# The softmax of a six-head attention, head by head instead of all heads at once

### What is the reference?

```python
s = einsum(qb, kb)                      # q and k are RMS-normed, q is times 64 ** -0.5
s = jnp.where(valid, s + bias, NEG_INF)
m = jnp.max(s, axis=-1, keepdims=True)
p = jnp.where(valid, jnp.exp(s - m), 0.0)
l = jnp.sum(p, axis=-1)
o = einsum(p, vb) / l[..., None]
...
y = y * jax.nn.sigmoid(y @ w_glu + b_glu)             # the state-space half
mix = jnp.concatenate([ssm, attn], axis=-1) @ w_out
```

### What was edited?

The scores come out negated: the factor of q has a minus sign, and so has the bias table made on the host. So the minimum is the bias that the exponential needs, and the multiplication by -1 is gone; the exponential has scale -1. VectorE now takes one head after the other: bias added, drain, two reductions. ScalarE starts on a head when its minimum is there. VectorE then scales head by head, and copies the turned head hh-1 behind the scaling of head hh. TensorE's wait for the probabilities is moved into its loop over heads, one count per head.

```diff
-            pe.wait_ge(prob_ready, 1)
             pe.wait_ge(ypre_ready, CHW)
             pe.wait_ge(qkv_copied, 6)
             for hh in range(HEADS):
+                pe.wait_ge(prob_ready, hh + 1)
                 if hh >= 3:
                     pe.wait_ge(pT_copied, hh - 2)
...
-                dve.tensor_scalar(rs[:, :, 0:HEADS], rs[:, :, 0:HEADS], HD ** -0.5, None, ALU.mult)
+                dve.tensor_scalar(rs[:, :, 0:HEADS], rs[:, :, 0:HEADS], -HD ** -0.5, None, ALU.mult)
...
-            def score_added():
-
-                dve.wait_ge(ld_att, 32)
-                for hh in range(HEADS):
-                    dve.wait_ge(score_done, hh + 1)
-                    dve.tensor_tensor(prob[:, hh, :], bank[(4, 5, 6, 7, 1, 3)[hh]][:, 0:P + SEQ], prob[:, hh, :], ALU.add
-                                      ).then_inc(score_copied, 1)
-
             cols = ((0, P), (P, P + SEQ))
 
-            def largest():
-
+            def smallest(hh):
+
+                if hh == 0:
+                    dve.wait_ge(ld_att, 32)
+                dve.wait_ge(score_done, hh + 1)
+                dve.tensor_tensor(prob[:, hh, :], bank[(4, 5, 6, 7, 1, 3)[hh]][:, 0:P + SEQ], prob[:, hh, :], ALU.add
+                                  ).then_inc(score_copied, 1)
+                dve.drain()
                 for t, (a, b) in enumerate(cols):
-                    dve.tensor_reduce(nmax[:, t, :], prob[:, :, a:b], AX.X, ALU.max)
-                dve.drain()
-                dve.tensor_scalar(nmax, nmax, -1.0, None, ALU.mult).then_inc(max_ready, 1)
+                    last = dve.tensor_reduce(nmax[:, t, hh:hh + 1], prob[:, hh, a:b], AX.X, ALU.min)
+                last.then_inc(max_ready, 1)
+
+            def normed(hh):
+
+                dve.wait_ge(exp_done, 2 * hh + 2)
+                dve.reciprocal(lsum[:, :, hh:hh + 1], lsum[:, :, hh:hh + 1])
+                dve.drain()
+                for t, (a, b) in enumerate(cols):
+                    last = dve.tensor_scalar(prob[:, hh, a:b], prob[:, hh, a:b], lsum[:, t, hh:hh + 1], None, ALU.mult)
+                last.then_inc(prob_ready, 1)
+
+            def prob_turned(hh):
+
+                dve.wait_ge(pT_done, hh + 1)
+                dve.tensor_copy(probT[:, hh, :], bank[hh % 3][:, 0:P + SEQ]).then_inc(pT_copied, 1)
...
-            score_added()
-            dve.drain()
-            largest()
-
-            dve.wait_ge(exp_done, 2 * HEADS)
-            dve.reciprocal(lsum, lsum)
-            dve.drain()
-            for t, (a, b) in enumerate(cols):
-                last = dve.tensor_tensor(prob[:, :, a:b], prob[:, :, a:b],
-                                         lsum[:, t, :].unsqueeze(2).to_broadcast([P, HEADS, b - a]), ALU.mult)
-            last.then_inc(prob_ready, 1)
             for hh in range(HEADS):
-                dve.wait_ge(pT_done, hh + 1)
-                dve.tensor_copy(probT[:, hh, :], bank[hh % 3][:, 0:P + SEQ]).then_inc(pT_copied, 1)
+                smallest(hh)
+            for hh in range(HEADS):
+                normed(hh)
+                if hh > 0:
+                    prob_turned(hh - 1)
+            prob_turned(HEADS - 1)
...
-            act.wait_ge(max_ready, 1)
             for hh in range(HEADS):
+                act.wait_ge(max_ready, hh + 1)
                 for t, (a, b) in enumerate(((0, P), (P, P + SEQ))):
                     n = t * HEADS + hh
-                    act.activation(prob[:, hh, a:b], prob[:, hh, a:b], ACT.Exp, bias=att_s[:, 48 + n:49 + n],
+                    act.activation(prob[:, hh, a:b], prob[:, hh, a:b], ACT.Exp, scale=-1.0, bias=att_s[:, 48 + n:49 + n],
                                    accum_out=att_s[:, 60 + n:61 + n]).then_inc(exp_done, 1)
...
-        full = np.where(n > 0, -slope * diff + np.log(np.maximum(n, 1)), NEG).astype(np.float32)
+        full = np.where(n > 0, slope * diff - np.log(np.maximum(n, 1)), -NEG).astype(np.float32)
```

### Where does the old version spend its time?

One profiled execution on the slowest core, in us unless ns is written; L12 is line 12 of the kernel. 1 busy time (PEld: TensorE's weight loads), 2 busy tenths in 40 slices (PEclk: granted clock), 3 DMA queues, 4 the chain that ended last, 5 costly groups with the idle time before them and its releaser, 6 DMA issues.

```text
span 1178.9 us, 20612 instructions
## 1 busy us (share of the span) xinstructions
PE 892.6 (76%) x9332; PEld 541.2 (46%) x9332; DVE 212.9 (18%) x488; ACT 142.9 (12%) x331; POOL 55.1 (5%) x35
## 2 busy tenths in 40 slices
PE   8878989676666666665689999978766568667675
PEld 6646566343333333332358865644433334334333
DVE  7994231000000000000022225100000000000000
ACT  5235021000000000000020002100000000000001
POOL 3770000000000000000000000000000000000000
PEclk9998999897988888888799999988889886987878
DMA  9336679999999999999999544999999999999997
GB/s 351 126 144 281 289 294 420 424 420 424 422 424 420 423 423 423 424 422 423 420 387 389 228 190 167 394 422 421 422 424 422 421 422 422 423 424 422 422 423 290
DMA packets 62509, 440.07 MB, mean 373 GB/s; under 512 B 6480, under 2 KB 8528, under 8 KB 21584
## 3 DMA queue, kind: packets, MB, share of 16 engines
q1 hardware_dynamic: 62416, 438.67, 90.1%
HBM read 437.60 MB, written 1.05 MB: 372 GB/s over the span
## 4 chain that ended last, share of the span: by engine, by line
SPq 59%; PE 21%; DMA 9%; DVE 2%; issue 1%; ACT 1%; DVEq 0%
SPq L317 48%; SPq L324 10%; DMA ring<-in_w_expert_up 8%; PE psum L845 6%; PE psum L516 3%; PE psum L468 2%; DMA ring<-in_w_in_conv 2%; PE psum L560 1%; PE psum L500 1%; PE psum L822 1%; PE psum L862 1%; PE psum L536 1%; PE psum L458 1%; ACT stage L1527 0%; DVE ring L1280 0%
## 5 line engine op out<-in xcount | busy, mean ns | idle before, releaser
L516 PE MATMUL psum<-ring,keep 128*32 128x256 f32 x4096 | 325.2, 474 | 242.8 <-issue 122.7
L516 PEld LDWEIGHTS psum<-ring,keep 128*32 128x32 f32 x4096 | 156.4, 131 | 399.2 <-issue 206.5
L1022 DVE TENSOR_TENSOR stage<-stage,psum 128x128 f32<-128x128 f32 x64 | 18.4, 288 | 757.1 <-ACT stage L1399 757.1
L560 PE MATMUL psum<-ring,keep 128*32 128x256 f32 x1536 | 92.8, 382 | 1.3 <-ACT keep L1404 1.3
L845 PE MATMUL psum<-keep,ring 128*128 128x256 f32 x384 | 83.7, 380 | 4.1 <-DMA ring<-in_w_in_conv 2.5
L1399 ACT ACTIVATE stage<-psum 128x128 f32<-128x128 f32 x64 | 17.7, 277 | 561.6 <-PE psum L516 561.6
L845 PEld LDWEIGHTS psum<-keep,ring 128*128 128x128 f32 x384 | 72.7, 190 | 14.7 <-DMA ring<-in_w_in_conv 3.1
L536 PE MATMUL psum<-stage,keep 32*128 32x256 f32 x1024 | 75.8, 411 | 1.0 <-ACT stage L1410 1.0
L500 PEld LDWEIGHTS psum<-keep 128*128 128x128 f32 x512 | 61.5, 197 | 15.5 <-issue 15.5
L500 PE MATMUL psum<-keep 128*128 128x128 f32 x512 | 67.2, 286 | 0.7 <-DVE keep L1004 0.7
L560 PEld LDWEIGHTS psum<-ring,keep 128*32 128x32 f32 x1536 | 45.4, 109 | 41.4 <-issue 17.0
(11 more groups left out here) (226 smaller groups left out, 591.6 us busy)
## 6 DMA issues: line engine op xcount, KB each, us to landing
ring<-in_w_expert_gate SPq DMA_DIRECT2D x128, 1024.0 KB, 30.4
ring<-in_w_expert_up SPq DMA_DIRECT2D x128, 1024.0 KB, 31.2
ring<-in_w_expert_down SPq DMA_DIRECT2D x48, 2048.0 KB, 32.0
stage<-in_w_expert_down SPq DMA_DIRECT2D x14, 2048.0 KB, 31.9
ring<-in_w_in_conv SPq DMA_DIRECT2D x6, 2048.0 KB, 20.6
ring<-in_w_in_even SPq DMA_DIRECT2D x2, 2048.0 KB, 13.4
ring<-in_w_out_even SPq DMA_DIRECT2D x2, 2048.0 KB, 10.1
stage<-in_w_expert_down SPq DMA_DIRECT2D x8, 512.0 KB, 24.9
```

Source lines behind the costliest of these rows:

```text
L516: last = pe.matmul(bank[0][c * CAP:(c + 1) * CAP, 0:256], x[:, k, :], both[:, k, :, c * P:(c + 1) * P], start=(k == 0), stop=(k == KD - 1))
L560: last = pe.matmul(bank[3][c * CAP:(c + 1) * CAP, 0:256], turned[b][:, f * CAP:(f + 1) * CAP], d[:, f * D + c * 256:f * D + c * 256 + 256] ...
```

### What were the times without the change?

| what | value |
|---|---|
| time, median of 3 (lowest to highest) | 1181.73 us (1180.9 to 1183.3) |
| the profiled execution: its time, its span | 1180.95 us, 1178.9 us |
| TensorE matmul busy | 892.6 us, 76% |
| VectorE busy | 212.9 us, 18% |
| ScalarE busy | 142.9 us, 12% |
| read from HBM | 437.60 MB, 372 GB/s over the span |
| mean granted TensorE clock | 0.888 |

### What did the forecast say?

The prediction took TensorE to bound the kernel where the change acts. A last copy 4.9 us later, including the GLU's 3.5, and perhaps 1 us of clock led to 1187.0 us, 8 times in 10 between 1183.8 and 1190.5.

### Faster or slower?

Slower: a run takes 0.65% more time than it did.

| kernel | median (range), runs | ratio to before, 95% interval |
|---|---|---|
| before | 1182.51 us (1180.9 to 1184.26), 4 | 1 |
| changed | 1190.93 us (1187.85 to 1193.19), 4 | 1.0065 (1.0044 to 1.0085) |

The change makes the kernel slower by 0.65%, 7.7 us of 1182.51; the two medians lie 8.4 us apart. The profiled executions took 1187.85 us against 1180.95, their spans are 1185.8 against 1178.9 us: 6.9 us to account for.

The account below looks back on a forecast made before the run.

Parts of the forecast that it names:

- Held banks: Score adds free the first five GLU matmuls' banks; at about 1.25 us per head, the GLU ends 3.5 us later.
- Scaling behind the GLU: Four heads scaled after the GLU, about 0.8 us each, alternating with 0.54 us copies; last copy ends 4.9 us later.
- Clock: TensorE's new idle patches may cost it clock, perhaps 1 us.
- Passing on: TensorE's delay ahead of the experts: a later expert start moves the whole weight stream, so the delay is passed on.
- The way to faster: Reductions leave the GLU alone, scaling ends before it: 1.95 us wait goes, time 1179.8 us; chance of over 0.2% faster 0.05.
- The waits: TensorE's delay at the held banks and behind the scaling together: the last copy ends near 120.6 us, 4.9 us later.

### Why was the prediction right in direction and short in size?

The main cause: TensorE, which bounds this stretch, is made to wait by the order of VectorE's program, once at the banks of the first GLU matmuls and once at the turns. Counted from the first score add, the last turned head is copied out after 22.11 us instead of 18.07. With both orders undone and all head-by-head instructions kept, the kernel took 1180.39 us, ratio 0.9982 (0.9966 to 0.9999), where the changed one took 1190.93. Each order was also undone alone: with all adds first it took 1186.53 us, with all scaling ahead of the copies 1184.38 us. A second part is clock: with the changed kernel's idle patches filled by matmuls on constants, and VectorE untouched, it took 1186.58 us instead of 1189.83, still 3.0 us above the kernel before at its side (1183.62).

- **Held banks: right.** The step was that a head takes VectorE 1.25 us where the add alone took 0.48, so the fifth GLU matmul waits and the GLU ends 3.5 us later. Measured: 1.17 us per head, and the GLU ends 15.78 us behind the first add instead of 12.31, 3.47 later. With the adds alone put first again, the GLU was back at 11.06 us and the kernel took 1186.53 us.
- **Scaling behind the GLU: right mechanism, somewhat too large.** The step was four scalings of 0.8 us that alternate with copies, and a last copy 4.9 us later. Measured: a cycle of 1.17 us, not 1.35, and a last copy 4.04 us later from the first add. But this order is dearer than the last copy shows. Putting all scaling ahead of the copies won 6.6 us with the adds left interleaved (1190.93 to 1184.38 us) and 6.1 us with the adds first (1186.53 to 1180.39 us). With the adds first, the last copy came 3.4 us earlier by the profiles, and the products with v, at a granted clock of 1.00, took 1.86 us less. That makes 5.3 of the 6.1 us. It is more than the change had brought, since the kernel before waited 1.95 us for its scaled heads and this one does not wait.
- **Clock: the term that was mis-sized.** The step was that TensorE's "new idle patches may cost it clock, perhaps 1 us", a size that came from no row. Beyond the 4.0 us of the later last copy, 3.7 of the 7.7 us of loss remain. The changed kernel was profiled twice; against the kernel before, stretches at half clock (a granted clock near 0.5, 1.2 GHz) add 3.1 us in one profile and 5.0 us in the other. The places are GLU matmuls at a granted clock of 0.57 in one execution (10.88 instead of 9.33 us for 42 records), routing and first gather of layer 0 (1.47 and 1.80 us) and first gather of layer 1 (1.63 us in both). The products with v are no part of it: they ran partly at half clock in the changed kernel (3.93 and 3.68 us from the last copy to the output projection) but in the kernel before as well (4.21 us). So the 3.25 us that filled patches won are not all the price of the change; the kernel before had slow products to win back too. Half-clock stretches in routing and gather also came in a kernel with 5.1 us of busy matmuls ahead of the GLU and no patches there, so they are not shown to be the change's work.

  The Trainium skill, "TensorE: Matmul & The Clock Gate", section "HAM oscillation — how this bites in real kernels", says that waits between short batches of matmuls put the array back to its lower clock, in an example where each wait is longer than the batch before it. The traces agree in direction, with shorter waits: in one of two profiles of the changed kernel the clock of 0.57 followed patches of 0.47 to 1.64 us, and with the patches filled the granted clock stayed at 1.00 from 96 to 134 us. So the order of VectorE's work also sets TensorE's speed.
- **Passing on: right.** The step was that a later expert start moves the whole weight stream. From the end of the first gather to the projection of layer 1 it took 453.27 us before and 453.61 us after, with the start 4.87 us later; a second profile of the changed kernel had 453.05 us.
- **The way to faster was a matter of order, and its number came out close by luck.** It needed the GLU untouched and the scaling done before its end, and was put at 1179.8 us, for the saved wait of 1.95 us alone. The kernel with both orders undone is just that and took 1180.39 us. But its output projection started 4.5 us earlier, since the products with v stayed at full clock (2.28 instead of 4.21 us), and a first gather of layer 1 at half clock took 1.63 us of that back.

In sum 5.3 us of loss were forecast (1187.0 after 1181.73), although the two sizes named for it, 4.9 and 1 us, make 5.9. The ratio gives 7.7 us of loss: on the 1181.73 us from which the forecast set out that is 1189.4 us, inside the range of 1183.8 to 1190.5, while the median of 1190.93 us lies 0.4 us above it. The waits were 0.9 us too large, the clock 2.7 us too small, so the two errors partly cancel.

What stays open is what decides, from one execution to the next, whether a half-clock stretch falls on the GLU, the routing or a gather. For routing and gather of layer 0 the eight profiles give a hint and no proof. In the two kernels whose output projection started first (115.38 and 119.90 us) it took 43.45 and 43.14 us from there to the end of the gather; in the six profiles where it started between 120.81 and 125.62 us it took 44.55 to 44.94 us. A later start as such, and not the patches, may be what brings the slow stretch. Also open is the last part of what putting the scaling first won, 0.9 us with the adds first and about 1.8 us without.

### What carries over to other kernels?

Before a stage is made finer, ask which of its steps release something to the bounding engine, here the adds that free PSUM banks, and let those run first in a block; then do the rest piece by piece. An in-order engine must not be made to stand at a late event (the copy of a turned head) while work that is ready (four scalings) lies behind it in its program. And count a gap in TensorE's work twice: as the wait, and as the clock that may be lost after it. Here the products with v, behind turns with gaps, took 3.68 to 4.21 us, and 2.27 or 2.28 us without gaps.

### What did the runs show of the hardware that was not expected?

- A longer but busy path can cost much less than its length: 5.1 us of matmuls on constants ahead of the GLU moved the output projection by 0.91 us only, and the time by 1.8 us (1184.73 after 1182.97). The kernel before lost 1.95 us to a wait and then ran the products with v at half clock (4.21 us from the last copy to the output projection); with TensorE busy that took 2.28 us.
- The same program draws different clocks. In two profiles of the changed kernel the GLU's last 42 records took 9.33 and 10.88 us, and its ten timed runs span 1187.66 to 1193.74 us.
- Splitting two reductions of VectorE into twelve of the same total width cost 3.21 instead of 2.61 us, 0.06 us for each of the ten more. The Trainium skill, "VectorE: DVE Perf Modes", section "The TRN2 errata — SBUF-src ops pay a fixed extra latency per instruction", says that operations that read SBUF pay a fixed extra per instruction, not a factor; the fixed term of its table for VectorE, 58 cycles at 0.96 GHz, makes an estimate of 0.06 us. The trace agrees for reductions that follow each other without a wait.
